# Adding the skip rows on GpSimd instead of by identity products on TensorE, in the state stage of a two-block network

### What is the reference?

```python
x_dt = xs * dt[..., None]
scores = einsum("bclgn,bcsgn->bclsg", c_in, b_in)
y_diag = einsum("bclsg,bclsgr,bcsgrp->bclgrp", scores, decay, x_dt)
chunk_states = einsum("bclgn,bclgr,bclgrp->bcgrpn", b_in, decay_to_end, x_dt)
# prev: the state carried into each chunk, h = chunk_decay * h + chunk_state
y_off = einsum("bclgn,bcgrpn,bclgr->bclgrp", c_in, prev, exp(a_cum))
y = y_diag + y_off + d_skip.reshape(G, R)[:, :, None] * xs
y = y.reshape(bsz, seqlen, SSD_WIDTH)
return grouped_rms_norm(y * silu(z), norm_w, SSD_GROUPS)
```

### Which lines change?

POOL adds the skip rows to `y`, once VectorE has put the carried part there, and VectorE waits for this before it adds DIAG. TensorE's identity products are gone. POOL prepares the first two tiles at once, then for each tile adds the skip rows of its two units and prepares the tile after the next.

```diff
+        skipped = ph.sem("skipped")
...
         @blk.gpsimd
         def _(po):
             tt = po.tensor_tensor
             po.wait_ge(rows_in, 16)
-            for t in range(NT):
+
+            def add_skip(u):
+                t, q = units[u]
+                po.wait_ge(off_d, u + 1)
+                tt(y[q][:, :, :], y[q][:, :, :], xd[t % 2][:, heads(q), :], ALU.add).then_inc(skipped, 1)
+
+            def prepare(t):
                 b = t % 2
                 xs = xbc[:, t, 0:SW].rearrange("p (h d) -> p h d", d=SP_)
                 po.wait_ge(x_in[t], 16)
...
                 tt(xdd[b][:, :, :], xs, bcast(ddt[:, t, :], SP_), ALU.mult)
                 tt(xdt[b][:, :, :], xs, bcast(dts[:, 0, SH * t:SH * (t + 1)], SP_), ALU.mult)
                 tt(xd[b][:, :, :], xs, bcast(skip[:, :], SP_), ALU.mult).then_inc(prepared, 1)
+
+            prepare(0)
+            prepare(1)
+            for t in range(NT):
+                po.drain()
+                for u in (SG * t, SG * t + 1):
+                    add_skip(u)
+                po.drain()
+                if t + 2 < NT:
+                    prepare(t + 2)
...
                 ve.drain()
+                ve.wait_ge(skipped, u + 1)
                 ve.wait_ge(diag_p, u + 1)
                 tt(y[q][:, :, :], y[q][:, :, :], h64(DIAG), ALU.add).then_inc(diag_d, 1)
...
                 for i in range(HG):
-                    h = HG * q + i
-                    o = ps[:, DIAG, i * SP_:(i + 1) * SP_]
-                    te.matmul(o, seg[q][:, seg_slot(i), :], xdt[b][:, h, :], start=True, stop=False)
-                    mm = te.matmul(o, ident, xd[b][:, h, :], start=False, stop=True)
+                    mm = te.matmul(ps[:, DIAG, i * SP_:(i + 1) * SP_], seg[q][:, seg_slot(i), :], xdt[b][:, HG * q + i, :],
+                                   start=True, stop=True)
                 mm.then_inc(diag_p, 1)
```

### Where does the old version spend its time?

The page is one execution under the profiler, slowest core; times in us unless marked ns, Lnnn a source line. Parts: engine busy times, 40 slices in busy tenths (PEclk is TensorE's granted clock), DMA queues, the critical chain, the costliest instruction groups (busy, mean ns, idle before and its releaser), DMA issues. The chain is left out here.

```text
span 3384.8 us, 53151 instructions
## 1 busy us (share of the span) xinstructions
PE 2930.1 (87%) x21240; PEld 2511.9 (74%) x21240; DVE 1904.6 (56%) x2344; ACT 1274.1 (38%) x1812; POOL 713.8 (21%) x454
## 2 busy tenths in 40 slices
PE   8999987987576996899999959799999895958699
PEld 7999976877344785687877848699999774745487
DVE  3365735775484434888888845300278675665421
ACT  3000004563554322677777733201111265433311
POOL 3222303332280000212222110223322231210000
PEclk9999997998687997899999979899999897888799
DMA  5465322010413633999999943434465703040421
GB/s 182 161 208 188 129 88 72 31 34 9 86 46 147 229 112 132 340 399 399 399 398 399 356 175 106 144 117 154 157 228 188 274 20 139 8 152 28 181 99 50
DMA packets 253596, 572.37 MB, mean 169 GB/s; under 512 B 22944, under 2 KB 96928, under 8 KB 251824
## 3 DMA queue, kind: packets, MB, share of 16 engines
q1 hardware_dynamic: 205088, 455.58, 37.6%
q10 hardware_dynamic: 37936, 74.40, 6.0%
q0 software_dynamic: 10400, 40.03, 3.7%
HBM read 442.35 MB, written 126.42 MB: 168 GB/s over the span
## 5 line engine op out<-in xcount | busy, mean ns | idle before, releaser
L386 PE MATMUL pin_psum<-pin_sb_w,pin_sb_hT 128*128 128x354 f32 (+1 forms) x5376 | 979.7, 345 | 15.1 <-DVE pin_sb_hT L332 5.4
L386 PEld LDWEIGHTS pin_psum<-pin_sb_w,pin_sb_hT 128*128 128x128 f32 x5376 | 940.6, 190 | 51.6 <-DVE pin_sb_hT L332 6.1
L4260 DVE TENSOR_TENSOR moe_sb_wlo<-moe_sb_raw,moe_sb_whi 128x2048 fp32r<-128x2048 f32 x192 | 437.7, 2286 | 92.3 <-ACT moe_sb_whi L4072 92.2
L4072 ACT ACTIVATE moe_sb_whi<-moe_sb_raw 128x2048 fp32r<-128x2048 f32 x192 | 367.2, 1916 | 137.8 <-DMA moe_sb_raw<-in_w_gate 48.1
L309 ACT ACTIVATE pin_sb_xt<-pin_psum,pin_sb_ss 128x353 f32<-128x353 f32 (+1 forms) x112 | 63.6, 588 | 565.0 <-PE pin_psum L386 495.4
L361 DVE TENSOR_SCALAR pin_sb_xt<-pin_psum,pin_sb_ss 128x353 f32<-128x353 f32 (+1 forms) x112 | 69.0, 625 | 330.9 <-PE pin_psum L386 330.7
L4334 PE MATMUL moe_psum<-moe_sb_whi,moe_sb_xhi 128*128 128x512 f32 x512 | 204.6, 400 | 19.4 <-DVE moe_sb_xlo L4264 19.4
L262 POOL CAST pin_sb_w<-pin_sb_raw 128x2832 fp32r<-128x2832 f32 (+1 forms) x26 | 74.3, 2857 | 633.1 <-PE pin_psum L386 588.4
L4334 PE MATMUL moe_psum<-moe_sb_whi,moe_sb_xlo 128*128 128x512 f32 x512 | 201.3, 393 | 0.0
L4334 PE MATMUL moe_psum<-moe_sb_wlo,moe_sb_xhi 128*128 128x512 f32 x512 | 201.1, 393 | 0.0
L264 POOL TENSOR_TENSOR pin_sb_w<-pin_sb_raw,pin_sb_w 128x2832 fp32r<-128x2832 f32 (+1 forms) x26 | 187.8, 7221 | 3.9 <-issue 0.7
(11 more groups left out here) (708 smaller groups left out, 5655.9 us busy)
## 6 DMA issues: line engine op xcount, KB each, us to landing
moe_sb_raw<-in_w_gate SPq DMA_DIRECT2D x64, 1024.0 KB, 12.4
moe_sb_raw<-in_w_up SPq DMA_DIRECT2D x64, 1024.0 KB, 14.0
moe_sb_raw<-in_w_down SPq DMA_DIRECT2D x64, 1024.0 KB, 12.7
scratch_proj<-pin_sb_xt ACTq DMA_DIRECT2D x16, 1412.0 KB, 6.4
scratch_proj<-pin_sb_xt ACTq DMA_DIRECT2D x12, 1792.0 KB, 6.3
pin_sb_raw<-in_w_in SPq DMA_DIRECT2D x15, 1412.0 KB, 6.8
pin_sb_raw<-in_w_in SPq DMA_DIRECT2D x11, 1792.0 KB, 9.0
scratch_ybuf<-moe_sb_yb ACTq DMA_DIRECT2D x32, 512.0 KB, 6.8
```

What stands on the lines that cost most here:

```text
L386: mm = te.matmul(ps[:, t, 0:cols], hT[a_part][:, k, t * P:(t + 1) * P], wt[b][w_part][:, k, :], start=(k == 0 and n == 0), stop=(k == KD - ...
L4072: s.activation(whi[q][:, :, :], raw[q][:, :, :], ACT.Copy).then_inc(hi, 1)
L4260: tt(wlo[q][:, :, :], raw[q][:, :, :], whi[q][:, :, :].bitcast(F32), ALU.subtract).then_inc(lo, 1)
```

### How fast was the old version?

| | before |
|---|---|
| median of 3 runs | 3385.51 us (3384.93 to 3390.5) |
| span of the profiled execution | 3384.8 us |
| mean granted TensorE clock, as a share of full | 0.919 |
| busy over the whole span: TensorE, VectorE, ScalarE, POOL | 87%, 56%, 38%, 21% |
| first and last start of an identity product in this stage | 2692.6 and 2801.4 us |

### What happened to the run time?

Change in run time: +0.25%.

The changed kernel takes 3396.55 us (median of 11 runs) and the kernel before, on the same chip, 3387.08 us. The ratio is 1.0025, with a 95% interval of 1.0014 to 1.0036, so the change makes the kernel slower by about 0.25%, or 8.5 us (the two medians are 9.5 us apart). Nearly all of this lies in the stage: the profiled executions span 3384.8 and 3393.7 us, 8.9 us apart. Read in the two traces from VectorE's clearing of the state `S` at its start to the clearing of the next stage's `S`, the stage took 138.0 us before (2675.84 to 2813.86) and 145.9 us after (2674.00 to 2819.90), 7.9 us more.

The account below looks back on a forecast made before the run. The prediction took a loop between POOL and VectorE, about 13.2 us a tile, as the new limit in place of TensorE. It summed 3385.5 - 1 - 5 × 0.4 to about 3382.5 us, between 3374 and 3390 us.

Parts of the forecast that it names:

- a gain of 3 us: Whole kernel: about 3382.5 us from 3385.5 us, by about 1 us at the start and 0.4 us in each of five tiles.
- 2 us won in the five tiles: State stage, five tiles: 0.2 to 1 us a tile won, entered in the sum as 5 × 0.4 us.
- 1 us at the start: Start of the state stage: about 1 us won, besides the gain in the five tiles.
- nothing in the last stretch: Last part: VectorE already busy 24.53 of 28.40 us, carrying the norms, so freed TensorE wins next to nothing.
- TensorE set the pace before: State stage before the change: POOL prepares, then waits 7.95 us for TensorE, so a tile takes about 14.0 us.
- a tile would fall below 11 us: State stage: without identity products TensorE saves 3.2 us a tile or more; below 11 us if TensorE still limits.
- the new limit is a loop: State-stage tiles: POOL's additions and VectorE's chain wait on each other, about 13.2 us a tile.
- its four terms: Tile loop: preparation 6.4 us, first addition 1.2, VectorE's chain some 4.2, second addition 1.2; given as about 13.2 us.
- an operation of 256 columns taken for a plain addition: POOL's skip addition: 0.723 us for 256 columns, hence an estimate of 1.0 to 1.4 us for 512.
- a cost put at nothing: State-stage loop: TensorE no longer the limit; the prediction gave no cost for a lower TensorE clock.
- the case that the prediction named for the slower side: State stage: slower POOL addition, each collision costing VectorE 0.5 us more; tile 15 us, end 3390 us; slower chance 0.14.

### Why was the prediction wrong?

The change made the kernel slower by 0.25% (ratio 1.0025; the medians are 3396.55 and 3387.08 us) where a gain of 3 us was forecast. It did so because POOL's addition of the skip rows stands in a loop with VectorE that by itself takes 14.43 us a tile, against 14.02 us for TensorE before, and because TensorE, with less work in a longer tile, lost its clock for part of the time, which made two of the tiles 16.2 us. (A tile is 128 rows, from one preparation on POOL to the next; the figures are for the five tiles in the middle of the state stage, of which the last also carries norms on VectorE.)

The state stage took 145.9 us instead of 138.0 us. Of these 7.9 us, 2.9 us are what the loop costs where the clock is held and 3.6 us the lost clock, both over the five tiles; 1.2 us are the stage's last stretch and 0.2 us its start. The first two come from a run of the changed kernel in which TensorE was given idle work where it waited: the clock returned to 1.00 in the four tiles without a norm (0.93 in the fifth), and the five tiles took 73.8 us, against 77.4 us in the changed kernel and 70.9 us before. The forecast had 2 us won in the five tiles, 1 us at the start and nothing in the last stretch. So it is off by 4.9 us in the length of the loop, 3.6 us in the clock, and 1.2 us each at the start and in the last stretch; why the last stretch grew no run shows.

Point by point:

- That TensorE set the pace before was right. It was busy for all of a 14.02 us tile, at a clock of 1.00.
- That a tile would fall below 11 us were TensorE still the limit was nearly right for TensorE's own work, but no run reached such a tile. With POOL's addition left out as well, and VectorE's wait for it, TensorE was busy for 11.06 us and a tile took 12.70 us: VectorE, busy for 11.46 us of it, holds the state that TensorE waits for. The most that removing the identity products gave in any run, with POOL's preparation as it stands, was this 1.3 us a tile (stage 130.8 us, ratio 0.9971).
- That the new limit is a loop in which POOL's first addition waits behind its own preparation, and the second for VectorE, was right; its length is the step that failed by most. The forecast gave 13.2 us (its four terms as written add to 13.0), and the trace has 14.43 us: preparation 7.2 us (6.4 predicted), first addition 1.51 us (1.2), VectorE's chain 3.84 us (4.2), second addition 1.64 us (1.2), issue 0.22 us. The mis-sized terms are the addition and the preparation. The first was scaled from an operation of 256 columns taken for a plain addition, which is a multiplication in the next stage (0.723 us); the second came from the kernel before, where VectorE collided less. Cutting the addition to an eighth of its columns, with TensorE kept busy, brought the tile to 13.24 us.
- The other step that failed is a cost put at nothing without a reason: the forecast had TensorE merely idle in the new loop. In the trace its granted clock falls to the lower level, 1.2 GHz, about 4 us into a tile and stays there until some 6.5 us into the next. The same 16 diagonal products take 3.51 us instead of 1.97 us, ScalarE waits 5.96 us for TensorE's transposed rows instead of 3.57 us, and VectorE waits 3.92 us for the decays. The mean tile was 77.4 / 5 = 15.5 us, beyond even the 15 us of the case that the prediction named for the slower side, which had no clock in it.
- The expected gain of 1 us at the start did not come (28.05 us up to the third preparation, 27.86 us before). That the last stretch would gain nothing was right in that nothing was won; it lost 1.2 us.

That the slowdown is not the clock's alone is shown by the run in which the identity products were put back as overwritten work: the clock held at 1.00 and a tile took 15.18 us, 1.16 us more than before with the same work on TensorE. That it is not the loop's alone is shown by the run with the idle work. Three things stay open. The 15.18 us are longer than the loop alone (14.43 us) and than TensorE alone (14.02 us), and no run takes apart how the two hold each other up. No run put the addition ahead of the preparation in POOL's program, so what that order costs by itself is not shown. The third is the moment at which the clock falls: in the changed kernel it fell at least half a microsecond ahead of TensorE's 1.29 us wait, with half of the identity products put back it fell in some tiles and not in others, and with no addition on POOL it held at 1.00 with TensorE busy for 11.06 of 12.70 us.

VectorE's growth follows the kind of operand. Beside POOL's work the gate took 1.86 us instead of 0.69 us, the state's decay 1.78 us instead of 0.68 us and the mask 2.60 us instead of 1.23 us; the operations that read PSUM kept their 0.68 to 0.69 us. The Trainium skill, in "SBUF — State Buffer", section "SBUF: two separate sides", says that a VectorE operation with two SBUF inputs and a GpSimd operation that reads SBUF exclude one another for a whole instruction; the trace agrees in which operations grew. It agrees in size as well: each of the three ended 0.54 to 1.08 us after the POOL operation that was under way when it began, which is 0.13 to 0.15 us less than it takes undisturbed, so nearly all of the growth is a wait for POOL to finish.

### What carries over to other kernels?

Work that is taken from the engine that sets the pace is a gain only up to the next chain: here VectorE allowed 1.3 us a tile, and a dependent addition of 1.5 to 1.65 us twice a tile on POOL cost more than that. Where a change leaves TensorE with less work and a longer loop, price its work at half clock too, and read the granted clock tile by tile; idle products placed where it waits, off the chain, are a cheap test of that price. Before a helper engine is given work inside a loop, see what stands ahead of it in that engine's own program: here the first addition of a tile started 0.16 us after the 7 us of preparation ahead of it.

### What did the runs show of the hardware that was not expected?

- More work on TensorE made the stage shorter. With about 3 us a tile of idle products two tiles fell from 16.2 us to 14.4 and 14.5 us, at a granted clock of 1.00 instead of 0.80.
- POOL's plain addition of two 128x512 arrays took 1.26 us in the last two units, where VectorE was idle, and 1.51 to 1.66 us elsewhere. The Trainium skill, in "GPSIMD Engine Reference", section "3.1 Elementwise — side-by-side cycle accounting", gives 4497 ns for an addition of 2048 columns; the estimate from it for 512 is 1.12 us. The trace has more even without a collision:

```profile
2801.88 1.26 POOL L2689 TENSOR_TENSOR ssd_sb_y<-ssd_sb_y,ssd_sb_xd 128x512 f32<-128x512 f32 x1 [4.88 <-DVE ssd_sb_y L2805]
```

- An addition of 64 columns instead of 512 (8 of each head's 64), an eighth, still took 0.57 to 0.70 us on POOL, so the short one is far from an eighth of the price.
